# Experts' 128-row blocks in three rounded passes, with a ring of 14 weight buffers

**Profiler page.** The page is one execution under the profiler, slowest core; times in us unless marked ns, Lnnn a source line. Parts: engine busy times, 40 slices in busy tenths (PEclk is TensorE's granted clock), DMA queues, the critical chain, the costliest instruction groups (busy, mean ns, idle before and its releaser), DMA issues.

```text
span 1515.7 us, 13761 instructions
## 1 busy us (share of the span) xinstructions
PE 1313.4 (87%) x5153; PEld 779.0 (51%) x5153; DVE 530.1 (35%) x781; ACT 335.1 (22%) x574; POOL 310.0 (20%) x494
## 2 busy tenths in 40 slices
PE   4995498989989999899996399999999999999930
PEld 4442145766768785788885144444444444444410
DVE  5599595744642233232333600010001000110035
ACT  3200002222442252334432001111111111111123
POOL 5059601998000000000000001111111111111114
PEclk8998699988899999999996599999999999999975
DMA  9000040302260040000035296879999999999453
GB/s 314 10 1 0 0 166 29 98 28 70 84 240 1 14 167 0 15 15 21 21 126 227 85 356 241 313 278 414 414 413 403 398 388 388 390 392 392 179 202 158
DMA packets 67075, 282.29 MB, mean 186 GB/s; under 512 B 12192, under 2 KB 20464, under 8 KB 41408
## 3 DMA queue, kind: packets, MB, share of 16 engines
q1 hardware_dynamic: 55104, 259.82, 44.4%
q0 software_dynamic: 8384, 17.21, 3.3%
q10 hardware_dynamic: 3520, 4.36, 0.8%
HBM read 265.11 MB, written 25.69 MB: 192 GB/s over the span
## 4 chain that ended last, share of the span: by engine, by line
PE 80%; DVE 6%; POOL 6%; ACT 2%; issue 2%; DMA 2%; SPq 1%; POOLq 0%; ACTq 0%; DVEq 0%
PE bank L855 15%; PE bank L876 11%; PE bank L862 8%; PE bank L484 6%; PE bank L663 6%; PE bank L665 6%; PE bank L664 6%; PE bank L614 4%; PE bank L538 4%; PE bank L528 3%; DVE h L1572 2%; PE bank L707 2%; PE bank L743 2%; PE bank L558 1%; PE bank L626 1%
## 5 line engine op out<-in xcount | busy, mean ns | idle before, releaser
L855 PE MATMUL bank<-raw,xw 128*128 128x512 f32 x512 | 229.5, 602 | 2.8 <-DVE xw L1575 2.8
L1575 DVE TENSOR_TENSOR hid<-gate_act,bank 64x512 f32<-64x512 f32 (+1 forms) x34 | 23.2, 683 | 522.2 <-PE bank L855 306.4
L876 PE MATMUL bank<-raw,hidT 128*64 128x512 f32 (+1 forms) x544 | 178.7, 596 | 1.1 <-ACT hidT L1516 1.1
L1572 DVE SCALAR_TENSOR_TENSOR yT<-conv_in,taps,yT 128x1024 f32<-128x1024 f32 x120 | 163.1, 1359 | 4.4
L855 PEld LDWEIGHTS bank<-raw,xw 128*128 128x128 f32 x512 | 97.0, 192 | 120.8 <-issue 116.6
L528 PE MATMUL bank<-xT,slab 128*128 128x512 f32 x256 | 115.3, 613 | 40.4 <-ACTq L1287 40.4
L1193 POOL DMA_INDIRECT y_rows<-yb,rows_of_block x34 | 32.7, 963 | 499.3 <-ACT yb L1525 499.3
L862 PE MATMUL bank<-raw,xw 128*64 128x512 f32 x576 | 130.8, 596 | 0.0
L876 PEld LDWEIGHTS bank<-raw,hidT 128*64 128x64 f32 (+1 forms) x544 | 66.7, 162 | 87.5 <-issue 84.9
L528 PEld LDWEIGHTS bank<-xT,slab 128*128 128x128 f32 x256 | 50.2, 197 | 104.7 <-issue 62.6
L1524 ACT ACTIVATE yb<-bank 64x512 f32<-64x512 f32 (+1 forms) x34 | 20.2, 593 | 298.0 <-PE bank L876 298.0
(11 more groups left out here) (306 smaller groups left out, 1984.0 us busy)
## 6 DMA issues: line engine op xcount, KB each, us to landing
raw<-moe_w SPq DMA_DIRECT2D x192, 1024.0 KB, 13.6
h<-x SPq DMA_DIRECT2D x16, 512.0 KB, 6.7
ytile<-y_rows SPq DMA_DIRECT2D x8, 1024.0 KB, 7.2
slab<-w_in SPq DMA_DIRECT2D x3, 2048.0 KB, 13.9
slab<-xk_w SPq DMA_DIRECT2D x2, 2048.0 KB, 10.5
slab<-xv_w SPq DMA_DIRECT2D x2, 2048.0 KB, 9.8
slab<-w_out SPq DMA_DIRECT2D x2, 2048.0 KB, 9.2
w_rows<-xq_w SPq DMA_DIRECT2D x8, 512.0 KB, 3.5
```

The costliest lines, as they stand in the source:

```text
L855: last = nc.tensor.matmul(bank[2 + part][:], xw[:, k, :], w[:, c, :], start=(k == 0), stop=(k == KD - 1))
L876: last = nc.tensor.matmul(out, hidT[:, g, 0:rows], w[:, f, half * BANK:(half + 1) * BANK], start=(g == 0), stop=(g == KF - 1))
L1572: return V.scalar_tensor_tensor(out=out, in0=a, scalar=s, in1=b, op0=op0, op1=op1)
L1575: return V.tensor_tensor(out, a, b, op)
```

**Old kernel.**

| what | value |
|---|---|
| median of 3 executions (lowest, highest) | 1519.0 us (1516.47, 1523.17) |
| the profiled execution's own time; its span | 1517.46 us; 1515.7 us |
| TensorE busy over the span | 87% |
| first and last expert matmul in the chain of waits | 866.44 us; ends 1448.24 us |
| share of DMA engines busy, 1200 to 1300 us | 0.99 |
| the same, 945 to 960, 960 to 975, 990 to 1005 us | 0.84, 0.68, 0.67 |
| the same, 1410 to 1420 and 1420 to 1430 us | 0.81, 0.10 |
| subtraction for a low half, 128x2048 (VectorE, wout_lo) | 2288 ns |
| gather of tokens, issue to landing, median 1100 to 1400 us | 9.8 us |

**Computes.**

```python
def hierarchical_moe(h, wg, bg, we, be, w1, w3, w2):
    ...
    gates = g_w * jax.nn.softmax(top_l, axis=-1)
    expert = g_idx * EPG_CONST() + top_i
    ...
    def expert_block(args):
        xblk, e = args
        hid = jax.nn.silu(xblk @ w1[e]) * (xblk @ w3[e])
        return hid @ w2[e]
    yb = lax.map(expert_block, (xb, block_expert))
    y = yb.reshape(cap, d) * slot_gate[:, None].astype(yb.dtype)
    out = jnp.zeros((t + 1, d), y.dtype).at[slot_tok].add(y)[:t]
```

**Modification.** For each 128-row block whose expert has no second block (14 of the 34: the two fixed ones and 12 others) both products become three passes: high by high, high by low, low by high. ScalarE copies each piece to a rounded high half in one of four new buffers, and VectorE subtracts it from the piece in place, which leaves the low half. The tokens and the hidden rows are parted likewise. The four high buffers take the place of four ring buffers: 18 become 14. The order of experts is made while TensorE inverts the assignment, ahead of the rows' numbers instead of behind them. `gate_act` is gone: the gate is written to `hid` and multiplied there. The gather of block i+2 waits for up_b of block i where block i is parted, since the parted tokens lie in its buffer.

```diff
-    RAW_AT = (128, 136, 144, 152, 96, 104, 112, 120, 0, 8, 16, 24, 32, 40, 160, 168, 176, 184)
+    RAW_AT = (128, 136, 144, 152, 96, 104, 112, 120, 0, 8, 16, 24, 176, 184)
+    HIGH_AT = (32, 40, 160, 168)
...
+    split = [rows == P and sum(b[3] == w for b in plan) == 1 for _, _, rows, w in plan]
...
+    for g, n in enumerate(split_steps):
+        at_step = max(n - 3, split_steps[g - NHIGH // 2] if g >= NHIGH // 2 else -1)
+        if at_step >= 0:
+            parted_behind[steps[at_step]].append(n)
...
+            def parts_in(i, part):
+                n = high_no[i, part]
+                pe.wait_ge(table_lo_ready, WHI0 + n + 1)
+                return whi[n % NHIGH], raw_lo[piece_no[i, part] % NRAW]
...
+                    if split[i]:
+                        hi, lo = parts_in(i, UP_L[2 * part + half])
+                        for c in range(HALF):
+                            k = half * HALF + c
+                            last = split_product(bank[2 + part][:], xw_hi[:, k, :], xw_lo[i % 2][:, k, :],
+                                                 hi[:, c, :], lo[:, c, :], k == 0, k == KD - 1)
...
             def gather(i):
                 _, n, rows, _ = plan[i]
+                if i >= 2 and split[i - 2]:
+                    pool.wait_ge(up_b_done, i - 1)
...
+            weights_high(split_steps[0:1])
+            tokens_high(0)
+            weights_high(split_steps[1:2])
             for i in range(NP_):
                 if plan[i][2] == P:
                     gate_of(i)
                 if i > 0:
                     hidden_out(i - 1)
+                weights_high(parted_behind[i, "up_a"])
                 if plan[i][2] < P:
                     gate_of(i)
+                if i + 1 < NP_ and split[i + 1]:
+                    tokens_high(i + 1)
+                weights_high(parted_behind[i, "up_b"])
                 if i > 0:
                     rows_out(i - 1)
+                    weights_high(parted_behind[i - 1, "down"])
...
+                if split[i]:
+                    last.then_inc(xprod_ready, 1)
+                    dve.wait_ge(hT_hi_ready, 2 * NT + split_no[i] + 1)
+                    last = tt(xw_lo[i % 2][:], xprod[i % 2][:], xw_hi[:].bitcast(F32), ALU.subtract)
...
+            def weights_low(of):
+                for n in of:
+                    i, what = steps[n]
+                    for part in step_parts[what]:
+                        piece, to = piece_no[i, part] % NRAW, high_no[i, part]
+                        dve.wait_ge(table_hi_ready, WHI0 + to + 1)
+                        tt(raw_lo[piece][:], raw[piece][:], whi[to % NHIGH][:].bitcast(F32), ALU.subtract)\
+                            .then_inc(table_lo_ready, 1)
...
+            weights_low(split_steps[0:1])
             weigh_tokens(0)
+            weights_low(split_steps[1:2])
             for i in range(NP_):
+                if i > 0:
+                    hidden_low(i - 1)
+                weights_low(parted_behind[i, "up_a"])
                 gate_up(i)
                 if i + 1 < NP_:
                     weigh_tokens(i + 1)
+                weights_low(parted_behind[i, "up_b"])
+                if i > 0:
+                    weights_low(parted_behind[i - 1, "down"])
```

More of the change, by code:

```diff
@@ L239, in hymba_layer @@
     assert at[0] <= 176
-    by_place = sb("by_place", 176, [P, NE, NE])
-    ovcmp = sb("ovcmp", 180, [P, MAXOV, NE])
+    by_place = sb("by_place", 92, [P, NE, NE])
+    ovcmp = sb("ovcmp", 198.5, [P, MAXOV, NE])
     at[0] = 192
@@ L250, in hymba_layer @@
     HALF = KD // 2
-    RAW_AT = (128, 136, 144, 152, 96, 104, 112, 120, 0, 8, 16, 24, 32, 40, 160, 168, 176, 184)
-    NRAW = len(RAW_AT)
+    RAW_AT = (128, 136, 144, 152, 96, 104, 112, 120, 0, 8, 16, 24, 176, 184)
+    HIGH_AT = (32, 40, 160, 168)
+    NRAW, NHIGH = len(RAW_AT), len(HIGH_AT)
     raw = [sb(f"raw{i}", at_kb, [P, HALF, F]) for i, at_kb in enumerate(RAW_AT)]
+    raw_lo = [sb(f"raw_lo{i}", at_kb, [P, HALF, F], F32R) for i, at_kb in enumerate(RAW_AT)]
+    whi = [sb(f"whi{i}", at_kb, [P, HALF, F], F32R) for i, at_kb in enumerate(HIGH_AT)]
     xg = [sb(f"xg{i}", 80 + 4 * i, [P, D]) for i in range(2)]
+    xprod = [sb(f"xprod{i}", 80 + 4 * i, [P, KD, P]) for i in range(2)]
+    xw_lo = [sb(f"xw_lo{i}", 80 + 4 * i, [P, KD, P], F32R) for i in range(2)]
     xw = sb("xw", 88, [P, KD, P])
-    gate_act = sb("gate_act", 92, [P, F])
-    hid = sb("hid", 94, [P, F])
+    xw_hi = sb("xw_hi", 88, [P, KD, P], F32R)
+    hid = sb("hid", 92, [P, F])
+    hidT_lo = sb("hidT_lo", 94, [P, KF, P], F32R)
     hidT = sb("hidT", 196.5, [P, KF, P])
+    hidT_hi = sb("hidT_hi", 196.5, [P, KF, P], F32R)
     yb = [sb(f"yb{i}", 198.5 + 4 * i, [P, D]) for i in range(2)]
@@ L363, in hymba_layer @@
     raw_in = [sem(f"raw_in{i}") for i in range(NRAW // 2)]
+    xprod_ready = sem("xprod_ready")
     slots_ready = sem("slots_ready")
@@ L460, in freed_by @@
         return (up_a_done if first else up_b_done), user + 1
+    split = [rows == P and sum(b[3] == w for b in plan) == 1 for _, _, rows, w in plan]
+    steps = []
+    for i in range(NP_):
+        steps += [(i, "up_a"), (i, "up_b")] + ([(i - 1, "down")] if i > 0 else [])
+    steps.append((NP_ - 1, "down"))
+    step_parts = {"up_a": UP_L[0:2], "up_b": UP_L[2:4], "down": DOWN}
+    split_steps = [n for n, (i, _) in enumerate(steps) if split[i]]
+    high_no = {(steps[n][0], part): 2 * g + j for g, n in enumerate(split_steps)
+               for j, part in enumerate(step_parts[steps[n][1]])}
+    parted_behind = {step: [] for step in steps}
+    for g, n in enumerate(split_steps):
+        at_step = max(n - 3, split_steps[g - NHIGH // 2] if g >= NHIGH // 2 else -1)
+        if at_step >= 0:
+            parted_behind[steps[at_step]].append(n)
+    WHI0 = 4 + 4 * KD
+    split_no = {i: n for n, i in enumerate(i for i in range(NP_) if split[i])}
     def same_bank(i, rows):
@@ L850, in up @@
                 for half in range(2):
-                    if rows == P:
+                    if split[i]:
[4 more added lines that the diff above has]
+                                                 hi[:, c, :], lo[:, c, :], k == 0, k == KD - 1)
+                    elif rows == P:
                         w = piece_in(i, UP_L[2 * part + half])
@@ L867, in down, with by_feature @@
                 rows = plan[i][2]
-                pe.wait_ge(hidT_ready, i + 1)
+                if split[i]:
+                    pe.wait_ge(pT_lo_ready, 2 * NT + split_no[i] + 1)
+                else:
+                    pe.wait_ge(hidT_ready, i + 1)
                 wait_for(pe, yb_ready, i)
+                def by_feature(w):
+                    return w[:].rearrange("p c n -> p (c n)").rearrange("p (f d) -> p f d", d=D)
                 for part in range(2):
-                    w = piece_in(i, DOWN[part])[:].rearrange("p c n -> p (c n)").rearrange("p (f d) -> p f d", d=D)
+                    if split[i]:
+                        hi, lo = (by_feature(w) for w in parts_in(i, DOWN[part]))
+                        for f in range(KF // 2):
+                            g = part * (KF // 2) + f
+                            for half in range(2):
+                                cols = slice(half * BANK, (half + 1) * BANK)
+                                last = split_product(bank[5 + half][:], hidT_hi[:, g, :], hidT_lo[:, g, :],
+                                                     hi[:, f, cols], lo[:, f, cols], g == 0, g == KF - 1)
+                        continue
+                    w = by_feature(piece_in(i, DOWN[part]))
                     for f in range(KF // 2):
@@ L891, in _ @@
             down(NP_ - 1)
+            pe.wait_ge(slots_ready, 4)
             further = pe.value_load(meta[0:1, MAXOV:MAXOV + 1], min_val=0, max_val=MAXOV)
@@ L1004, in _ @@
                 if n < NRAW:
+                    if RAW_AT[n] == 176:
+                        sp.wait_ge(slots_ready, 3)
                     if RAW_AT[n] == 128:
@@ L1009, in _ @@
                             full(sp, ("h2", NT - 1, half))
-                    if RAW_AT[n] == 40:
-                        full(sp, ("h2T", NT - 2, 1))
-                        sp.wait_ge(xn_out[0], 16 * NT // 2)
                 else:
@@ L1017, in _ @@
                     if place >= NFIX:
-                        sp.wait_ge(slots_ready, 3)
+                        sp.wait_ge(slots_ready, 1)
                         expert[place] = sp.value_load(order[0:1, place:place + 1], min_val=0, max_val=NE - 1)
@@ L1022, in _ @@
                 load_piece(n % NRAW, part, expert[place], raw_in[n % NRAW // 2])
+            sp.wait_ge(slots_ready, 4)
             further = sp.value_load(meta[0:1, MAXOV:MAXOV + 1], min_val=0, max_val=MAXOV)
@@ L1209, in _ @@
                 pool.wait_ge(xn_out[b], 16 * NT // 2)
-            pool.wait_ge(slots_ready, 2)
+            pool.wait_ge(slots_ready, 3)
             gather(0)
@@ L1218, in _ @@
             scatter(NP_ - 1)
+            pool.wait_ge(slots_ready, 4)
```

(76 more changed lines are left out.)

**Effect.** Run time stayed within half a per cent, down by 0.33%.

The changed kernel takes 1512.9 us (median of 9 executions, 1509.45 to 1516.36) against 1517.9 us for the kernel before (9 executions beside it). The ratio is 0.9967, 95% interval 0.9951 to 0.9983: faster by 5 us, a third of a per cent, where 23 us were forecast. The profiled execution has a span of 1513.1 us.

A forecast was written before the change was run, and what follows sets the result against it. It took the weight loads' pace, 34.0 us a pair, to bound the steady part once TensorE was faster. Gains 10 + 22 - 11 + 2, about 23 us, gave 1496 us, 8 times in 10 between 1478 and 1517 us.

The forecast's parts named there:

- Three passes save about 4.6 us a parted block: Expert stage, TensorE: 24 matmuls a parted block save 0.19 us each, about 4.6 us; 14 blocks save 65 us.
- The loads' pace sets a floor: Expert stage: a pair's 12.6 MB of weights need 34.0 us, against TensorE's 34.8 now and about 30.2 then.
- The steady part shrinks by 12 x 0.8, 10 us: Expert stage: the 12 pairs of the steady part shrink to the pace of the loads, about 10 us gained.
- the tail after the last load: End of expert stage: TensorE's work after the loads stop falls from 30 us to about 8, 22 us less.
- the sum: Whole kernel: 10 + 22 - 11 + 2, about 23 us faster.
- Four buffers less cost 11 us of loads' time: Weight ring: four buffers less are loaded later, 4 x 2.83, an 11 us loss.
- The two fixed blocks save 9 us and cost 7: Fixed blocks: three passes save 9 us; parting tokens and weights ahead of them costs some 7 us.
- VectorE and ScalarE have room: Expert stage: about 20 and 18 us a pair fit in 34; order may hold TensorE 1 to 3 us, hidden by loads.
- The way to the other side: Expert stage: program-order waits, ring of 14 and late gather make a pair 36 us, time 1532 us; slower by over 0.5%: 0.11.

**Why the prediction was right and wrong.**

The kernel came out 5 us faster (ratio 0.9967, interval 0.9951 to 0.9983) where 23 us faster was forecast: right in direction, wrong in size.

**The main cause.** The change takes some 65 us from TensorE, but two other limits stand right behind TensorE's old pace of 34.8 us a pair (one block of 64 rows and one of 128, with 12 loads of 1 MB), and each alone is enough to keep nearly all of the gain away. One is the stream of weights, 201 MB, which already kept the DMA engines full in the kernel before: 395 GB/s from 1100 to 1400 us, and 400 GB/s after; the loads of a pair took 34.4 us before and 34.5 us after. The other is new: parting the weights (a copy on ScalarE, a subtraction on VectorE) ahead of the tokens makes a round of waits of 34.1 us a pair. What shows it: the changed kernel took 1512.9 us. With only half the bytes loaded it took 1513.5 us, still at 34.2 us a pair. With the weights parted one step earlier and all bytes loaded it took 1511.6 us, and ScalarE waited for landings. With both it took 1477.3 us, with a pair at 30.6 us. With both limits lifted, then, 41 us of the 65 are had against the kernel before. (The Trainium skill, "DMA: Bandwidth & Descriptors", section "Measured (HBM→SBUF, 128 partitions, SWDGE, issued from GpSimd)", has 425 GB/s at 97% efficiency for 16 MB. The trace agrees: single slices of 7.5 us of the changed kernel's stretch reach 425 GB/s, with loads issued from SyncE, and the mean, with gathers and scatters among the loads, is 400.)

Point by point:

- *Three passes save about 4.6 us a parted block* (a 128-row block computed in three passes). Nearly right. With both limits gone a pair took 30.6 us against 34.8, 4.2 us less; the forecast had 30.2 for it.
- *The loads' pace sets a floor, so most of the saving can't be had.* Right, but only half of the story: the floor is there (with the weights parted earlier, halving the bytes took 34.3 us off), yet the changed kernel doesn't stand on it. It waited for no landing, and with half the bytes alone it gained nothing.
- *The steady part shrinks by 12 x 0.8, 10 us, to a pace of 34.0 us, and the tail after the last load by another 22 us.* This sum is the step that failed. The tail did shrink nearly as foreseen: from the last landing to the last copy of a block's product it was 31.7 us before and 12.4 us after, 19.3 less. But a shorter tail is a gain only if the loads don't end later. They couldn't end 10 us sooner: they already ran at their own pace of 34.4 us a pair while TensorE used 34.8, and only their lead grew. So the 10 us were counted against a stream that had nothing to give. (The pace was mis-sized too: 12.58 MB at the 367 GB/s read from the trace are 34.3 us, not 34.0.) In the traces the loads ended 16.6 us later (1439.1 us against 1422.5), where the sum had them end 1 us sooner (10 + 2 - 11), and of the 19.3 us that left 2.7. 8.6 us of the 16.6 are the later first expert matmul (875.1 us against 866.4). The other 8.0 are the loads' own: four buffers less alone make 11.0, so the faster TensorE gave back about 3 us and not 10.
- *Four buffers less cost 11 us of loads' time.* Right: the kernel before with a ring of 14 and nothing else let its last piece land 11.0 us later, counted from its first expert matmul, and its own time stayed the same (ratio 1.0008, 0.9982 to 1.0033), as TensorE's own work behind the last landing covered that.
- *The two fixed blocks save 9 us and cost 7.* Too hopeful at the start. From the issue of the first gather to the first expert matmul it took 7.95 us before and 14.2 us after. 3.9 us of this is the gather itself, 8.42 us against 4.49, as two pieces of weights were now issued beside it; kept back until the gather had landed, it took 4.09 us. The rest of the difference, 2.3 us, is copying and subtracting the tokens. The order of experts, put ahead of the rows' numbers, lies in line too, before that issue: from the end of the comparison that precedes both (row_of) to the issue of the gather it took 4.5 us before and 5.7 after. Up to the first matmul of the next 128-row block the balance was 3.2 us lost (68.6 us from the gather's issue against 65.4), where the sum had 2 us of gain.
- *VectorE and ScalarE have room; their order holds TensorE for 1 to 3 us a pair, which the loads' pace hides.* The busy times were a little high (18.3 and 16.0 us a pair, where 20 and 18 were estimated) and the idle time was right (2.8 us for each parted block). The slow matmuls behind it were not foreseen, and "hides" was wrong, though it cost little: it is the order that hides the loads. By its own order alone the changed kernel made 34.1 us a pair: with half the bytes to load and nothing else changed it still took 1513.5 us. So in the kernel as changed the round through VectorE (four subtractions of 2.29 us ahead of the tokens) is the limit that is met first, and the loads stand right behind it: taking that round away gave 1.3 us by the medians, within the uncertainty.
- *The way to the other side: the ring of 14 and the later gathers hold a pair at 36 us.* It did not come. A pair took 34.1 us, and TensorE waited for a gather only once, for the first.

What remains open: how much of the missing gain is due to which of the two limits can't be told from times, as their paces (34.1 us, and 34.4 to 34.5) differ by about 1%. What makes the half clock follow the same idle time in every second pair only is not shown either.

**What to carry to other kernels.**

Where an engine and the DMA stream run side by side at full load, the pace of the stream has to be read from its own landings, not from bytes and a rate, and the end is worked out once: either from the engine or from the last landing plus the work behind it, never by adding a gain at the pace to a gain at the tail. A lead that a ring has built up is worth having only if the change doesn't give away the ring. And two limits at nearly the same pace hide each other in every test of one edit: remove one, see nothing, and the conclusion "it isn't that" would be wrong for both; only the run with both taken away shows what each is worth.

**What the runs showed of the hardware.**

- The same idle time of 2.5 us of TensorE stood ahead of all 11 parted blocks from 1060 to 1402 us, and was followed in every second pair by some 3 us at a granted clock of 0.50 (1.2 GHz), with passes at a pitch of 0.43 us in place of 0.23; this cost the pair 1.4 us (34.8 us against 33.4).
- An indirect gather of 128 rows took 4.1 to 4.5 us to land with no load of weights beside it (4.09, 4.44 and 4.49 us in three kernels) and 8.4 to 8.7 us (8.42, 8.51, 8.61, 8.68 us in four kernels) when two loads of 1 MB were issued beside it.
- The parts in which a piece lands drifted apart as the stream went on: of the 32 increments of the semaphore of two pieces, the 16th and the 32nd came 2.5 us apart near 1043 us in the changed kernel and 13.7 us near 1396 us. By its bytes (12.58 MB a pair at 110.85 MB in 300 us) the queue needed 34.05 us for a pair of blocks; complete sets of 12 pieces landed every 34.5 us. In the kernel before the spread was 2.5 and at most 7.8 us.
